# LayerNorm sums of a convolution block: from rows broadcast over all partitions to columns, spread by diagonals

## The edit

Each sum over channels becomes a column: a tile of 128 tokens of the convolution (or of its squares) is the stationary operand, and one column of the constants 1/2048 is the moving one, so that a pair gives 8 matmuls of one column, each adding to one of four columns of a PSUM bank (mean of two token tiles, mean square of two). For the pairs 0 to 5 these matmuls stand between the matmuls of the next chunk, one behind each step k; for the pairs 6 and 7 all stand ahead of the last chunk as before. VectorE copies the four columns out and forms variance plus epsilon in two operations on two columns. ScalarE scales the identity by the mean columns, and TensorE spreads the mean over the partitions ahead of step k = 3 of the last chunk, the reciprocal deviation ahead of step k = 6 as before. The subtraction of the mean from the blocks waits for that spread, and is done three groups ahead, not four. The tiles `msq` and `var_bc` and their operations go.

```diff
--- before.py
+++ after.py
@@ -48,7 +48,7 @@
 POOL_LO = (0, 1, 2, 3)
 HI_AFTER_Y = ((), (5, 6), (7, 8), (9, 10), (11,), (12, 13), (14,), (15,), ())
 LO_AFTER_Y = ((), (4, 5), (6, 7), (8,), (9, 10), (11,), (12, 13), (14,), (15,))
-RSTD_K = 6
+MEAN_K, RSTD_K = 3, 6
 SHIFT_PAIRS = 2
 CENTER_PAIRS = 3
 MERGE_AT = 8
@@ -159,6 +159,7 @@
 
 SHIFT_STEP = step_of(CONV_AT[MERGE, SHIFT_PAIRS - 1, 0, 1]) + 1
 SQUARE_STEP = [max(step_of(centered_at(p)) + 1, step_of(centered_at(0)) + 1 + p) for p in range(PAIRS)]
+LATE_FROM = N_IN - 1
 SUM_STEP = [step + 1 for step in SQUARE_STEP]
 assert FULL[N_IN - 1] and all(N_IN + k in SPLIT_CHUNKS for k in range(BLOCKS))
 assert SHIFT_STEP + 2 <= step_of(CONV_AT[TAP, CENTER_PAIRS, 0, 0]) < N_IN
@@ -215,19 +216,19 @@
         rows = place("rows", TILES * D, f32, v_at)
         fin_g = place("fin_g", D, f32, v_at + 4 * TILES * D)
         sq = place("sq", SQ * 2 * TOK, f32)
-        var_bc = place("var_bc", TOK, f32)
 
         assert used[0] <= 229344, used[0]
         bdw, lng, lnb, nrm = vec[:, 0:16], vec[:, 16:32], vec[:, 32:48], vec[:, 48:56]
         half4, x_eps, x_r = stat[:, 0:4], stat[0:XC, 4:4 + X_COLS], stat[0:XC, 8:8 + X_COLS]
-        v_var, v_eps, v_r = stat[:, 24:24 + TILES], stat[:, 12:12 + TILES], stat[:, 14:14 + TILES]
+        v_mean, v_sq, v_msq = (stat[:, 24 + n * TILES:24 + (n + 1) * TILES] for n in range(3))
+        v_eps, v_r = stat[:, 12:12 + TILES], stat[:, 14:14 + TILES]
         row_ss, row_eps, row_r = stat[:, 16:20], stat[:, 20:22], stat[:, 22:24]
 
         u = [ctx.enter_context(nc.psum_tensor(f"u{n}", [P, BANK], f32)) for n in range(UBANKS)]
         acc = [ctx.enter_context(nc.psum_tensor(f"acc{n}", [P, BANK], f32)) for n in range(2)]
         bc_ps = ctx.enter_context(nc.psum_tensor("bc_ps", [P, BANK], f32))
         col_ps = ctx.enter_context(nc.psum_tensor("col_ps", [P, BANK], f32))
-        shift, mean_bc, sq_bc = col_ps[:, 0:TOK], bc_ps[:, 0:TOK], bc_ps[:, TOK:2 * TOK]
+        shift, mean_bc = col_ps[:, 0:TOK], bc_ps[:, TOK:2 * TOK]
 
         def part(t, n, size):
             return t[:, n * size:(n + 1) * size]
@@ -441,13 +442,14 @@
                 if SQUARE_STEP[p] >= N_IN:
                     square(p)
             make_hi(N_IN + LOOK)
-            act.wait_ge(square_used, PAIRS)
-            nc.scalar.activation(msq[:, :], bc_ps[:, 0:TOK], ACT.Square).then_inc(mean_sq, 1)
+            act.wait_ge(sums_read, 1)
+            for t in range(TILES):
+                nc.scalar.activation(diag_m[:, t * P:(t + 1) * P], ident[:, :], ACT.Copy, scale=v_mean[:, t:t + 1])\
+                  .then_inc(mean_diag, 1)
 
             act.wait_ge(gate_ready, RAW_GATES)
             nc.scalar.activation(gate[:, 0:RAW_GATES * TOK], gate[:, 0:RAW_GATES * TOK], ACT.Silu).then_inc(raw_silu, 1)
 
-            act.wait_ge(var_col, TILES)
             act.wait_ge(v_rstd, 1)
             for t in range(TILES):
                 nc.scalar.activation(diag[:, t * P:(t + 1) * P], ident[:, :], ACT.Copy, scale=v_r[:, t:t + 1])\
@@ -589,19 +591,18 @@
 
 
 
+            dve.wait_ge(square_used, PAIRS)
+            nc.vector.tensor_scalar(stat[:, 24:24 + 2 * TILES], bc_ps[:, 0:2 * TILES], 1.0, None, op0=ALU.mult)\
+              .then_inc(sums_read, 1)
+            dve.wait_ge(sums_read, 1)
+            nc.vector.tensor_tensor(v_msq, v_mean, v_mean, ALU.mult).then_inc(mean_sq, 1)
             dve.wait_ge(mean_sq, 1)
-            nc.vector.tensor_tensor(var_bc[:, :], sq_bc, msq[:, :], ALU.subtract).then_inc(var_set, 1)
-            dve.wait_ge(var_set, 1)
-            for t in range(TILES):
-
-                nc.vector.scalar_tensor_tensor(out=diag[:, t * P:(t + 1) * P], in0=var_bc[:, t * P:(t + 1) * P], scalar=1.0,
-                                               in1=ident[:, :], op0=ALU.mult, op1=ALU.mult,
-                                               accum_out=v_var[:, t:t + 1]).then_inc(var_col, 1)
-            dve.wait_ge(var_col, TILES)
-            nc.vector.tensor_scalar(v_eps, v_var, EPS, None, op0=ALU.add).then_inc(v_eps_set, 1)
+            nc.vector.scalar_tensor_tensor(out=v_eps, in0=v_sq, scalar=EPS, in1=v_msq, op0=ALU.add, op1=ALU.subtract)\
+              .then_inc(v_eps_set, 1)
+
             def take_mean_off(g):
                 piece, n = blocks_of(blocks_in(conv, g)), Y_GROUPS[g][1] - Y_GROUPS[g][0]
-                nc.vector.tensor_tensor(piece, piece, over(bc_ps[:, 0:TOK], n), ALU.subtract).then_inc(mean_off, 1)
+                nc.vector.tensor_tensor(piece, piece, over(mean_bc, n), ALU.subtract).then_inc(mean_off, 1)
 
             def scale(g):
                 piece, n = blocks_of(blocks_in(conv, g)), Y_GROUPS[g][1] - Y_GROUPS[g][0]
@@ -621,7 +622,8 @@
                 nc.vector.tensor_tensor(blocks_in(y_lo, g), blocks_in(conv, g), blocks_in(y_hi, g).bitcast(f32),
                                         ALU.subtract).then_inc(y_lo_set, 1)
 
-            for g in range(4):
+            dve.wait_ge(mean_spread, 1)
+            for g in range(3):
                 take_mean_off(g)
             dve.wait_ge(v_bc, 1)
             scale(0)
@@ -629,8 +631,8 @@
             for g in range(len(Y_GROUPS)):
                 apply_gate(g)
                 if g + 2 < len(Y_GROUPS):
-                    if g + 4 < len(Y_GROUPS):
-                        take_mean_off(g + 4)
+                    if g + 3 < len(Y_GROUPS):
+                        take_mean_off(g + 3)
                     scale(g + 2)
                 split_y(g)
                 for k in LO_AFTER_Y[g]:
@@ -719,6 +721,14 @@
                                             start=True, stop=True)
                 last.then_inc(v_bc, 1)
 
+            def spread_mean():
+
+                pe.wait_ge(mean_diag, TILES)
+                for t in range(TILES):
+                    last = nc.tensor.matmul(mean_bc[:, t * P:(t + 1) * P], ones[:, :], diag_m[:, t * P:(t + 1) * P],
+                                            start=True, stop=True)
+                last.then_inc(mean_spread, 1)
+
             def project(i):
 
                 lo = PAD if ORDER[i][0] == PART_G else FIRST
@@ -730,10 +740,14 @@
                     for k in range(KD):
                         if i == 0 and k % KX == 0:
                             pe.wait_ge(h_set, k // KX + 1)
+                        if i == N_IN - 1 and k == MEAN_K:
+                            spread_mean()
                         if i == N_IN - 1 and k == RSTD_K:
                             spread_rstd()
                         at = (i % RAW) * D + k * P
                         last = nc.tensor.matmul(to, w_raw[:, at:at + P], hk(h, k, lo), start=k == 0, stop=k == KD - 1)
+                        for p in sums_beside(i):
+                            add_sum(p, k)
                 else:
                     wait_lo(pe, i)
                     for k in range(KD):
@@ -752,30 +768,34 @@
                                             start=c == 0, stop=c == 2 * SHIFT_PAIRS - 1)
                 last.then_inc(shift_bc, 1)
 
-            def add_sums(p):
-
-                wait_centered(pe, p)
-                if p == 0:
-                    pe.wait_ge(shift_set, 1)
-                for side in range(2):
-                    nc.tensor.matmul(mean_bc, ones_e[:, :], part(conv, 2 * p + side, TOK),
-                                     start=p == 0 and side == 0, stop=p == PAIRS - 1 and side == 1, skip_group_check=True)
-                pe.wait_ge(squared, p + 1)
-                for side in range(2):
-                    last = nc.tensor.matmul(sq_bc, ones_e[:, :], part(sq, 2 * (p % SQ) + side, TOK),
-                                            start=False, stop=p == PAIRS - 1 and side == 1, skip_group_check=True)
-                last.then_inc(square_used, 1)
+            def add_sum(p, n):
+
+                if n == 0:
+                    wait_centered(pe, p)
+                    if p == 0:
+                        pe.wait_ge(shift_set, 1)
+                if n == 2 * TILES:
+                    pe.wait_ge(squared, p + 1)
+                of_sq, side, t = n // (2 * TILES), n % (2 * TILES) // TILES, n % TILES
+                src = part(sq, 2 * (p % SQ) + side, TOK) if of_sq else part(conv, 2 * p + side, TOK)
+                last = nc.tensor.matmul(bc_ps[:, of_sq * TILES + t:of_sq * TILES + t + 1], src[:, t * P:(t + 1) * P],
+                                        ones_e[:, 0:1], start=p == 0 and n == 0, stop=p == PAIRS - 1 and side == 1,
+                                        skip_group_check=True)
+                if n == 4 * TILES - 1:
+                    last.then_inc(square_used, 1)
+
+            def sums_beside(i):
+
+                return [p for p in range(PAIRS) if SUM_STEP[p] + 1 == i and i < LATE_FROM]
 
             for i in range(N_IN - 1):
                 project(i)
                 if i == SHIFT_STEP:
                     sum_for_shift()
-                for p in range(PAIRS):
-                    if SUM_STEP[p] == i:
-                        add_sums(p)
```

(11 more changed lines are left out.)

## The program it belongs to

```python
def layernorm(x, g, b):
    mu = jnp.mean(xf, axis=-1, keepdims=True)
    var = jnp.mean(jnp.square(xf - mu), axis=-1, keepdims=True)
    return (xf - mu) * lax.rsqrt(var + EPS) * g + b

def conformer_conv_mixer(h, w_in, w_dw, b_dw, ln_g, ln_b, w_out):
    u = h @ w_in                       # 1024 -> 3 * 2048
    a, b, gate = jnp.split(u, 3, axis=-1)
    v = a * jax.nn.sigmoid(b)
    v = causal_dwconv(v, w_dw) + b_dw
    v = layernorm(v, ln_g, ln_b)
    return (jax.nn.silu(v) * jax.nn.silu(gate)) @ w_out

def reference(x, ...):
    x = x + conformer_conv_mixer(rmsnorm(x, norm_g[0]), ...)
    return rmsnorm(x, final_g)
```

## Where the time went without the edit

| | |
|---|---|
| time, median of 3 runs | 285.01 us |
| the profiled execution's own time / span of its slowest core | 286.06 us / 284.3 us |
| span and granted TensorE clock, cores 0 to 3 (median) | 284.2 us, 0.822 |
| span and granted TensorE clock, cores 4 to 7 (median) | 282.3 us, 0.871 |
| busy: TensorE, VectorE, ScalarE, GpSimd | 252.8, 225.7, 188.4, 176.2 us |
| GpSimd adds of partial products (L677), 96 | 143.5 us |
| VectorE taps (L541), 256 | 103.9 us |
| TensorE sums of the convolution (L761) and of its squares (L765), 32 records each | 9.8 and 10.2 us |

### One profiled run, no edit

One profiled execution on the slowest core, in us unless ns is written; L12 is line 12 of the kernel. 1 busy time (PEld: TensorE's weight loads), 2 busy tenths in 40 slices (PEclk: granted clock), 3 DMA queues, 4 the chain that ended last, 5 costly groups with the idle time before them and its releaser, 6 DMA issues.

```text
span 284.3 us, 4010 instructions; the slowest of 8 cores (282.2 to 284.3 us)
## 1 busy us (share of the span) xinstructions
PE 252.8 (89%) x1344; PEld 230.1 (81%) x1344; DVE 225.7 (79%) x429; ACT 188.4 (66%) x366; POOL 176.2 (62%) x132
## 2 busy tenths in 40 slices
PE   0179999999999599996999999999989599999991
PEld 0159999999999499995999998888867478888880
DVE  0497489898998897896998989999995789866043
ACT  2437379897895997796987988984325676663021
POOL 1800019999999999999999999999436000000000
PEclk9999888888888778887688888899888768888886
DMA  6953974534453443344243301344221399700021
GB/s 146 304 208 122 264 251 143 180 91 139 141 146 93 139 148 90 135 150 148 74 148 98 126 3 50 101 146 122 102 88 60 106 278 369 284 0 1 0 76 74
DMA packets 11254, 37.98 MB, mean 134 GB/s; under 512 B 1376, under 2 KB 1632, under 8 KB 11232
## 3 DMA queue, kind: packets, MB, share of 16 engines
q1 hardware_dynamic: 11232, 37.71, 42.0%
HBM read 36.66 MB, written 1.05 MB: 133 GB/s over the span
## 4 chain that ended last, share of the span: by engine, by line
PE 50%; issue 19%; POOL 13%; ACT 8%; DMA 4%; DVE 3%; SPq 1%; DVEq 0%; POOLq 0%; ACTq 0%
PE u L736 15%; PE u L743 15%; PE u L790 13%; POOL pacc L677 9%; PE bc_ps L765 3%; POOL pacc L682 3%; ACT w_hi L365 3%; ACT prod L409 2%; DMA x_sb<-xT_dram 2%; PE bc_ps L761 2%; DMA w_raw<-w_out_dram 2%; ACT pacc L409 1%; PE bc_ps L710 1%; ACT pacc L406 1%; SPq L337 0%
## 5 line engine op out<-in xcount | busy, mean ns | idle before, releaser
L677 POOL TENSOR_TENSOR pacc<-pacc,prod 128x512 f32<-128x512 f32 x96 | 143.5, 1529 | 27.8 <-ACT prod L409 27.7
L541 DVE SCALAR_TENSOR_TENSOR acc<-v,wdw,acc 128x256 f32<-128x256 f32 x256 | 103.9, 482 | 0.0
L409 ACT ACTIVATE prod<-v,wdw 128x256 f32<-128x256 f32 x192 | 83.6, 500 | 18.1 <-POOL pacc L677 17.9
L743 PE MATMUL u<-h_hi,w_hi 128*128 128x286 f32 (+1 forms) x296 | 95.2, 322 | 0.0
L743 PE MATMUL u<-h_hi,w_lo 128*128 128x286 f32 (+1 forms) x296 | 93.4, 316 | 0.0
L743 PE MATMUL u<-h_lo,w_hi 128*128 128x286 f32 (+1 forms) x296 | 93.4, 316 | 0.0
L491 DVE TENSOR_TENSOR w_lo<-w_raw,w_hi 128x1024 fp32r<-128x1024 f32 x49 | 69.8, 1432 | 17.4 <-ACT w_hi L365 17.4
L743 PEld LDWEIGHTS u<-h_hi,w_hi 128*128 128x128 f32 x296 | 64.9, 219 | 0.4
L743 PEld LDWEIGHTS u<-h_lo,w_hi 128*128 128x128 f32 x296 | 64.9, 219 | 0.3
L743 PEld LDWEIGHTS u<-h_hi,w_lo 128*128 128x128 f32 x296 | 64.7, 219 | 0.0
L365 ACT ACTIVATE w_hi<-w_raw 128x1024 fp32r<-128x1024 f32 x53 | 55.4, 1050 | 10.5 <-PE u L790 4.9
(11 more groups left out here) (64 smaller groups left out, 183.8 us busy)
## 6 DMA issues: line engine op xcount, KB each, us to landing
w_raw<-w_in_dram SPq DMA_DIRECT2D x48, 512.0 KB, 3.8
w_raw<-w_out_dram SPq DMA_DIRECT2D x16, 512.0 KB, 7.2
x_sb<-xT_dram SPq DMA_DIRECT2D x4, 288.0 KB, 5.6
rows<-x_rows_dram SPq DMA_DIRECT2D x2, 512.0 KB, 9.7
out_dram<-rows SPq DMA_DIRECT2D x4, 256.0 KB, 2.1
fin_g<-final_g_dram SPq DMA_DIRECT2D x1, 512.0 KB, 8.3
wdw<-w_dw_dram SPq DMA_DIRECT2D x1, 248.0 KB, 8.7
ident<-ident_dram SPq DMA_DIRECT2D x1, 64.0 KB, 7.5
```

The source lines that it names most:

```text
L409: nc.scalar.activation(dst, tap(c, k), ACT.Copy, scale=weight(c, k)).then_inc(prod_ready, 1)
L541: nc.vector.scalar_tensor_tensor(out=a, in0=tap(c, k), scalar=weight(c, k), in1=a, op0=ALU.mult, op1=ALU.add)\
L677: nc.gpsimd.tensor_tensor(total, total, part(prod, fill % PROD, 2 * TOK), ALU.add)\
L743: last = nc.tensor.matmul(to, stationary(w, i, k), hk(hp, k, lo), start=k == 0 and n == 0, stop=k == KD - 1 and n == 2)
```

## Measured

Run time went up by 2.3%.

The change makes the kernel slower: 292.25 us (median of 9 runs) against 285.48 us for the kernel before on the same chip, a ratio of 1.023 with a 95% interval of 1.021 to 1.025. The forecast was 282.7 us.

What follows compares the result with a forecast made beforehand. The prediction saw TensorE, GpSimd and VectorE all without room, with VectorE's last taps setting when the last pair is ready. It summed 1.0 us upstream and 1.3 us in the tail to 2.3 us saved: 282.7 us, range 280.6 to 284.8.

Steps and rivals of the forecast that it cites:

- The wait falls behind four more steps of products.: In the middle, TensorE's 2.5 us wait for the first squares would be covered by four more steps of products.
- The way to the other side that was named: Ahead of the last pair TensorE idles, its clock falls, 16 records cost 2.7 us more: about 286.4 us; slower 0.11.
- The cheaper sums: On TensorE, a pair's sums take 1.3 to 1.7 us instead of 2.1; six pairs save 2.4 to 4.8 us.
- The upstream gain: Ahead of the last taps, little of TensorE's saving reaches the end, as other engines hold their pace: 1 us.
- The tail: Behind the last taps, earlier sums and shorter statistics, less an added diagonal and spread, bring the rsqrt spread 1.3 us earlier.

## Review

### Why the prediction was wrong

**The main cause was not in the sum.** The kernel went from 285.48 to 292.25 us because on one to four of the eight cores TensorE's clock fell to 1.2 GHz at about 134 us and stayed there for 24 us, through the three chunks in which one-column sums stand between the products and 3 us beyond them. A step with its sum took 1.14 us there instead of 0.71 us, 18 steps 7.7 us, and the core with the fall ended at 291.1 us where one without it ended at 283.4 us. The metric takes the slowest core. With the first three pairs' sums started one chunk later, so that the waits beside them were at most 0.4 us, no core fell there, and the kernel took 281.75 us against 282.44 us for the kernel before on that chip; with a longer wait ahead of the same sums all eight cores fell and it took 292.26 us. With four wide sums a chunk (256 columns moving) between the products in place of the eight thin ones, four cores fell and all four had their clock back within 4 us; whether the width or the number of the sums did this, no run separates. On a third chip the changed kernel took 288.6 us, and with the later start and 13 of the 16 late products of each of the last two pairs left out 280.45 us.

**"The wait falls behind four more steps of products."** This is the step that failed. I counted the 2.5 us wait for the first squares as removed, and put the clock in the middle of the kernel at nothing. The wait shrank to between nothing and 0.7 us on the first chip, and what was left of it was enough: in the profile the cores with waits of 0.24, 0.24 and 0.48 us kept the clock, those with 0.52 and 0.68 us lost it. The kernel before lost the clock at the same place on all its cores, for some 4 us. What had changed was not the fall but the way back.

**The way to the other side that was named.** I saw a falling clock only ahead of the last chunk, priced it at 2.7 us and gave all of "slower" a chance of 0.11. That did come: on a core that kept its clock in the middle, the grant is 0.50 from 211 to 221 us, where the kernel before had 0.81. But it is the smaller part. By the row that I had, products 0.43 us apart after a gap and 0.26 after some 3 us, a fall was a matter of 3 us; I did not ask what would bring the clock back when the work behind the gap is thin. The Trainium skill, "TensorE: Matmul & The Clock Gate", Part 1, has the direction of it: "the default state is throttled, and activity releases the throttle". The traces agree with the direction, and add that a TensorE that the profile shows 100% busy, with sums of one column in every step, was not released on the way (0.50 at 5.00 us busy of 5.00).

**The cheaper sums.** I priced 16 one-column records at 1.3 to 1.7 us a pair against 2.1 us before, and counted 2.4 to 4.8 us of TensorE saved. Nothing was saved. From start to start a record costs 0.13 us at the granted clock of 0.81, between products and in a row, so a pair costs 2.1 us as before: three products and a sum are 0.71 us apart, three products alone 0.44 us. My price was for the full clock (0.11 us was measured at a grant of 1.00), and the grant here was 0.81.

**The upstream gain.** Forecast 1.0 us; on the six cores that kept their clock the last merge came 2.0 to 3.2 us earlier, and on the core read in detail (213.24 to 211.25 us) VectorE's waits for TensorE's `v` were gone. With nothing saved on the sums, this fits the shorter wait for the first squares (2.73 us before, 0.12 us after on this core) and the low clock that no longer followed it; no run separates the two. Right direction, mis-sized to the low side, and for the time in part by luck, as half of the reason I gave did not hold. GpSimd's steady work, which I had full from 35 us, starts at 41.3 us; nothing in the sum hangs on it.

**The tail.** Forecast 1.3 us earlier, though the terms I named (0.7 + 1.5, less 0.7 and 0.64) give 0.9 us. From the last merge to the end of the second spread it came out 2.2 to 4.2 us longer, 8.0 to 11.3 us on the core read in detail. Behind a wait of 0.73 us for squares its clock fell again. The sums behind the merge were to end 0.7 us sooner and ended 1.1 us later (3.9 to 5.0 us): at the lower clock a one-column record costs 0.21 us. The statistics from the last sum to the epsilon shrank from 1.6 to 0.6 us, but this gave nothing, as TensorE now set the path: the diagonal of the reciprocal deviation stood ready at 219.15 us and its spread began at 222.01 us, behind six records, the mean's spread and six more records at the lower clock (6 records in 2.77 us). From the last sum to the end of the spread it was 6.3 us instead of 4.1 us. At a grant of 0.81, twelve records of 0.26 us and two spreads of 0.53 us (one was measured so on another core) make 4.2 us, an estimate: at that clock too the shorter statistics would have given this core nothing.

**The sum of it.** On this core -2.0 + 3.3 = +1.3 us at the start of the output product (225.32 to 226.64 us), and +1.2 us in the span; over the six cores without the fall in the middle the output product moved by -0.7 to +1.3 us, against the 2.3 us of gain that I forecast. That the tail's price comes in the main from the clock is read from the traces; no run put the tail back at the higher clock.

### What to carry to other kernels

Moving a reduction from a wide moving operand to one column need not save TensorE any time (here 16 records of 0.13 us took the place of 8 of 0.26 us), and it takes away wide work that stood where the clock came back: look for a gap ahead of such work, and ask what the records behind it stream. Put thin products where plain ones surround them and hardly anything is waited for, or keep wide ones. Price a small product by the distance from start to start, not by its share of a chain; and compare the granted clock core by core, since the slowest core pays for a fall that the others escape.

### What was not expected of the hardware

- The lower level of the clock lasted a little longer than the thin work did: 24 us with sums over three chunks (134.7 to 158.6 us, the last sum at 155.3 us), some 31 us with a wait of 5.7 us ahead of them, about 10 us with the sums of one chunk (those of pair 3, from 158 us).
- The same kind of sums between products left the clock alone when the waits beside them were short: 0.81 on core 5 of the changed kernel on the first chip (0.12 us idle), and 1.00 on all eight cores with the first sums one chunk later (up to 0.38 us at a time).
- A one-column float32 record costs, from start to start, 0.11 us at a grant of 1.00, 0.13 us at 0.81 and 0.21 us at 0.50, about the same in a row of its own and between other products. A record with 256 columns moving cost 0.26 us at 0.81.
- A grant of 0.81 held for most of the stretch from 100 us on on every core of the first chip, and came and went by groups of cores on the other two. The Trainium skill, "TensorE: Matmul & The Clock Gate", Part 1, names a peak-current limiter that takes a die to 13/16 of the clock when three of its cores run dense matmuls; 13/16 is 0.81, and the traces agree with the figure. They do not show it held throughout: with all eight cores at work, four cores of one chip had 1.00 and four 0.81 at 130 us in the same run.
